# A three-block layer stack on one core: the opening loads in another order, and one norm's statistics one memory pair later

## What was changed

The opening loads are issued in this order: residual tiles 0 to 3, the 96 gain columns of the vectors, weight unit 0, residual tiles 4 to 7, weight unit 1, constants, the other vector columns, units 2 to 7. Each of the first parts has a semaphore of its own. The first sweep takes its first pair through all eight chunks, then the second, with the statistics matmul after the second pair's chunk 2. At the first cross attention the statistics matmul stands behind memory pair 2 instead of in front of it. Some semaphores are shared to make room for the new ones: the matmuls of the cumulative sums and of lambda count on `cols_mm`, and the store of `rows` counts as one more auxiliary load.

```diff
         def ssm_pe(pe):
-            pe.wait_ge(sem["vec_in"], 32)
-            sweep_pe(pe, "b1_0_in", [("ssm_x", 8), ("ssm_x", 9)], 4)
+            for kc in range(8):
+                pe.wait_ge(sem["xg_ready"], 4 * GAIN["b1_0_in"] + kc // 2 + 1)
+                sweep_step_pe(pe, [("ssm_x", 8)], xgt, kc)
+            for kc in range(8):
+                sweep_step_pe(pe, [("ssm_x", 9)], xgt, kc)
+                if kc == 2:
+                    pe.wait_ge(sem["vec_in"], 32)
+                    pre_stats_pe(pe, "b1_0_in")
...
+        def x_half(eng, p):
+            eng.wait_ge(sem["x_in" if p < 2 else "x_rest"], 16)
+
         def ssm_act(act, own):
+            squares_act(act, "b1_0_in", x_half)
             act.wait_ge(sem["vec_in"], 32)
-            act.wait_ge(sem["x_in"], 16)
-            squares_act(act, "b1_0_in", lambda e, p: None)
...
         def ssm_dve(dve, own):
-            dve.wait_ge(sem["vec_in"], 32)
-            dve.wait_ge(sem["x_in"], 16)
+            dve.wait_ge(sem["gains_in"], 16)
             for p in range(4):
+                x_half(dve, p)
                 gain_dve(dve, "b1_0_in", p, g1(0, 0))
             rstd_dve(dve, own, "b1_0_in")
+            dve.wait_ge(sem["vec_in"], 32)
...
                 memory_pe(pe, "xa_k0", 1)
+                memory_pe(pe, "xa_k0", 2)
                 pre_stats_pe(pe, "xa_in0")
-                memory_pe(pe, "xa_k0", 2)
                 memory_pe(pe, "xa_k0", 3)
...
-            sp.dma_start(X[:, :, :], io["x"]).then_inc(sem["x_in"], 16)
-            sp.dma_start(VT[:, :], io["vec"]).then_inc(sem["vec_in"], 16)
-            sp.dma_start(CT[:, :], io["con"]).then_inc(sem["vec_in"], 16)
+            sp.dma_start(X[:, 0:4, :], io["x"][:, 0:4, :]).then_inc(sem["x_in"], 16)
+            sp.dma_start(VT[:, 0:96], io["vec"][:, 0:96]).then_inc(sem["gains_in"], 16)
...
-            for s in range(SLOTS):
+            load(0, 0)
+            sp.dma_start(X[:, 4:8, :], io["x"][:, 4:8, :]).then_inc(sem["x_rest"], 16)
+            load(1, 1)
+            sp.dma_start(CT[:, :], io["con"]).then_inc(sem["vec_in"], 16)
+            sp.dma_start(VT[:, 96:NVEC], io["vec"][:, 96:NVEC]).then_inc(sem["vec_in"], 16)
+            for s in range(2, SLOTS):
                 load(s, s)
```

More of the change, by code:

```diff
@@ L146 @@
     _at += _n
-LOADS = ["wdt", "mem", "pos2", "strict", "p0", "p1", "levels", "pos3", "router"]
+LOADS = ["wdt", "rows", "mem", "pos2", "strict", "p0", "p1", "levels", "pos3", "router"]
 def unit_of(name, p, kc):
@@ L176, in wait @@
         self.eng.wait_ge(self.sem, self.n)
-SEMS = """unit_used vec_in x_in aux_in out_ready own_act own_dve own_pool
+SEMS = """unit_used gains_in vec_in x_in x_rest aux_in out_ready own_act own_dve own_pool
 sq_ready stat_ready var_ready std_ready normed
-dt_mm dt_abs dt_ln dta_ready conv_base xbc_ready cs_mm
+dt_mm dt_abs dt_ln dta_ready conv_base xbc_ready cols_mm
 cb_mm cbm_ready btok_ready dte_in dte_ready xt_mm xdt_ready xde_ready st_mm st_ready
-cs_sent seg_in0 seg_in1 seg_ready ecs_ready e_ready g_ready cp_ready y_mm y_ready
+seg_in0 seg_in1 seg_ready ecs_ready e_ready g_ready cp_ready y_mm y_ready
 sc_mm s_read smax_ready exp_done p_ready pt_mm pts_ready o_mm o_evac
@@ L187 @@
 z_mm zabs_ready zln_ready spm_ready rs_mm rs_read sw_ready so_mm so_evac
-exp_in lam_mm exp_out lam_ready
+exp_in exp_out lam_ready
 hn_sq hn_stat hn_var hn_std hn_out
@@ L806, in ssm_pe @@
                 mm = nc.tensor.matmul(PB[4][0:32, c * P:c * P + P], DTA[:, c, :], upto, start=True, stop=True)
-            mm.then_inc(sem["cs_mm"], 1)
+            mm.then_inc(sem["cols_mm"], 1)
             for s in range(32):
@@ L878, in ssm_act @@
             silu_act(act, 2)
-            act.wait_ge(sem["cs_mm"], 1)
+            act.wait_ge(sem["cols_mm"], 1)
             nc.scalar.activation(CS_ROWS, PB[4][0:32, 0:T], ACT.Identity)
@@ L997, in ssm_dve @@
             x_conv_dve(dve, own, 2)
-            dve.wait_ge(sem["cs_mm"], 1)
+            dve.wait_ge(sem["cols_mm"], 1)
             own(nc.vector.tensor_copy(CS, PB[5][:, 0:64].rearrange("p (c h) -> p c h", c=2)))
@@ L1015, in ssm_pool @@
             pool.dma_start(io["rows"].rearrange("c h t -> h c t"),
-                           CS_ROWS.rearrange("h (c t) -> h c t", c=2)).then_inc(sem["cs_sent"], 16)
-            pool.wait_ge(sem["cs_sent"], 16)
+                           CS_ROWS.rearrange("h (c t) -> h c t", c=2)).then_inc(sem["aux_in"], 16)
+            wait_load(pool, "rows")
             for n in range(2):
@@ L1502, in ffn_pe @@
                 pe.wait_ge(sem["exp_in"], 1)
-                nc.tensor.matmul(PB[6][:, 0:8], ones, LAMP, start=True, stop=True).then_inc(sem["lam_mm"], 1)
+                nc.tensor.matmul(PB[6][:, 0:8], ones, LAMP, start=True, stop=True).then_inc(sem["cols_mm"], 1)
             for p in range(2, 22):
@@ L1526, in ffn_act @@
             if l:
-                act.wait_ge(sem["lam_mm"], 1)
+                act.wait_ge(sem["cols_mm"], 2)
                 nc.scalar.activation(LAME, PB[6][:, 0:8], ACT.Exp).then_inc(sem["exp_out"], 1)
```

## The computation

```
# block 1, layer 0, first mixer: norm, then the input projection of the scan
h   = rmsnorm(x, norm_g)              # x * rsqrt(mean(x^2) + eps) * g
zxd = h @ ssm_in_w                    # columns: z, x/B/C, dt
... conv, scan, gate, norm, out projection, added to x ...
# then cross attention over 256 memory tokens
h   = rmsnorm(x, norm_g)
q   = h @ xa_q_w
k, v = rmsnorm(mem, xa_mem_g) @ xa_kv_w
... softmax(q k) v @ xa_o_w, a feed-forward part, two further blocks, 64 experts ...
```

## Where the time went without the edit

| what | value |
| --- | --- |
| time, median of 3 runs | 3198.08 us (3197.57 to 3202.95) |
| the profiled execution, its own time | 3200.7 us |
| its span in the profile | 3198.9 us |
| TensorE matmul busy | 3125.3 us (98%) |
| VectorE, ScalarE, GpSimd busy | 1258.0, 704.9, 283.4 us |
| mean granted TensorE clock | 0.994 of full speed |
| weight units of 1,024 KB loaded on SyncE's queue | 290 |

### Profiler output for the unedited kernel

The page is one execution under the profiler, slowest core; times in us unless marked ns, Lnnn a source line. Parts: engine busy times, 40 slices in busy tenths (PEclk is TensorE's granted clock), DMA queues, the critical chain, the costliest instruction groups (busy, mean ns, idle before and its releaser), DMA issues.

```text
span 3198.9 us, 44256 instructions
## 1 busy us (share of the span) xinstructions
PE 3125.3 (98%) x18040; PEld 2426.9 (76%) x18040; DVE 1258.0 (39%) x2669; ACT 704.9 (22%) x1252; POOL 283.4 (9%) x240
## 2 busy tenths in 40 slices
PE   8999999999999999999999999999999999999998
PEld 7788899988899888998799988888454455544544
DVE  4622278463478445753357543431211111111111
ACT  3621121252221152102211132420111111111111
POOL 0210011070010100001100013200000000000000
PEclk9999999999999999999999999999999999999999
DMA  6543344433244433443244443235899999999996
GB/s 241 158 145 132 119 158 172 158 119 119 89 176 160 154 119 132 171 164 140 93 179 166 150 158 119 80 133 206 341 428 428 429 429 427 429 429 429 428 429 261
DMA packets 72432, 719.51 MB, mean 225 GB/s; under 512 B 8112, under 2 KB 8112, under 8 KB 10336
## 3 DMA queue, kind: packets, MB, share of 16 engines
q1 hardware_dynamic: 70416, 710.06, 56.0%
q0 software_dynamic: 1872, 7.38, 1.0%
HBM read 716.32 MB, written 1.08 MB: 224 GB/s over the span
## 4 chain that ended last, share of the span: by engine, by line
PE 85%; DMA 9%; DVE 4%; ACT 1%; issue 1%; POOL 0%; SPq 0%; DVEq 0%; POOLq 0%; ACTq 0%
PE bank L285 30%; PE bank L2393 11%; PE bank L3466 10%; DMA weight_ring<-in_experts 9%; PE bank L304 9%; PE bank L1392 8%; PE bank L3497 5%; PE bank L3451 3%; PE bank L3443 2%; PE bank L2691 1%; DVE residual L1137 1%; PE bank L1244 0%; PE bank L1224 0%; PE bank L487 0%; PE bank L1691 0%
## 5 line engine op out<-in xcount | busy, mean ns | idle before, releaser
L285 PE MATMUL bank<-normed_residual,weight_ring 128*128 128x256 f32 x2592 | 577.6, 381 | 0.0
L285 PEld LDWEIGHTS bank<-normed_residual,weight_ring 128*128 128x128 f32 x2592 | 488.9, 190 | 72.6 <-issue 8.7
L285 PE MATMUL bank<-arena,weight_ring 128*128 128x256 f32 x1368 | 303.6, 382 | 4.7 <-ACT arena L1751 3.9
L285 PEld LDWEIGHTS bank<-arena,weight_ring 128*128 128x128 f32 x1368 | 261.3, 192 | 41.6 <-issue 4.8
L3550 DVE TENSOR_TENSOR arena<-bank,arena 128x512 f32<-128x512 f32 x32 | 22.1, 692 | 615.7 <-PE bank L3466 615.7
L3466 PE MATMUL bank<-weight_ring,arena 128*64 128x512 f32 x1024 | 227.7, 593 | 3.1 <-DMA weight_ring<-in_experts 3.1
L3466 PE MATMUL bank<-arena 128*64 128x512 f32 x1024 | 226.6, 595 | 2.7 <-DVE arena L3544 2.7
L304 PE MATMUL bank<-gained_residual,weight_ring 128*128 128x256 f32 x896 | 205.0, 389 | 23.9 <-DVE gained_residual L378 12.0
L3497 PE MATMUL bank<-weight_ring,arena 128*64 128x512 f32 x992 | 219.7, 595 | 0.0
L304 PEld LDWEIGHTS bank<-gained_residual,weight_ring 128*128 128x128 f32 x896 | 174.4, 195 | 51.2 <-DVE gained_residual L378 14.0
L3466 PEld LDWEIGHTS bank<-weight_ring,arena 128*64 128x64 f32 x1024 | 72.5, 137 | 153.0 <-issue 139.0
(11 more groups left out here) (449 smaller groups left out, 4220.3 us busy)
## 6 DMA issues: line engine op xcount, KB each, us to landing
weight_ring<-in_stream SPq DMA_DIRECT2D x290, 1024.0 KB, 4.8
weight_ring<-in_experts SPq DMA_DIRECT2D x126, 2048.0 KB, 18.6
arena<-in_experts SPq DMA_DIRECT2D x66, 2048.0 KB, 18.9
arena<-rows POOLq DMA_DIRECT2D x8, 512.0 KB, 6.7
residual<-in_x SPq DMA_DIRECT2D x1, 1024.0 KB, 4.9
arena<-in_mem POOLq DMA_DIRECT2D x1, 1024.0 KB, 5.3
out<-gained_residual SPq DMA_DIRECT2D x4, 256.0 KB, 2.7
constants<-in_con SPq DMA_DIRECT2D x1, 612.5 KB, 7.2
```

Source lines behind the costliest of these rows:

```text
L285: mm = nc.tensor.matmul(PB[b][:, m * T:m * T + T], l, r, start=(kc == 0), stop=(kc == chunks - 1))
```

## On the chip

The kernel needs nearly the same time, 0.23% less.

The changed kernel took 3193.85 us (median of 14 runs, 3188.21 to 3196.87), beside 3199.51 us for the kernel before (14 runs, 3197.32 to 3203.54). The medians differ by 5.7 us; the ratio on record is 0.9977, or 7.4 us, with an interval of 0.997 to 0.9984, which is 5 to 10 us less. The forecast was 12.6 us less, at 3185.5. The profiled execution took 3194.5 us, its span is 3192.7 us: 6.2 us shorter than the span before.

A forecast was written before the change was run, and what follows sets the result against it. TensorE, busy 98% of the span, was taken to idle in two stretches, the opening being bound by the load queue. 3198.1 - 8.4 (opening) - 4.2 (first cross attention) = 3185.5 us, range 3181.5 to 3190.5.

The forecast's parts named there:

- The cross attention: First cross attention: the statistics matmul's 4.22 us wait for GpSimd's sums goes, nothing new waits; minus 4.2 us.
- The opening: Opening, bound by the load queue: with the new load order the dt matmuls start near 20.1 instead of 28.50; minus 8.4 us.
- the 22 matmuls that now come before the statistics: First sweep: four at 0.51 us and the rest at 0.24 end near 14.1, so the statistics end near 15.1.
- price for a memory pair: First cross attention: a memory pair of about 7.8 us fills the gap; the last, as long, covers 4.7 us to normalisation.
- The first weights: Opening loads: 560 KB instead of 2,185 KB go ahead of unit 0, which lands some 3.8 us earlier, near 7.7.
- The idle gap: Before dt: the ten matmuls left cover only half of the 4.7 us chain, so TensorE idles some 2.5 us.
- The whole program should move by the sum: After both places: everything later is released by what TensorE has used, so 3198.1 - 8.4 - 4.2 = 3185.5 us.
- The way to the other side: Behind the idle gap and dt: lower clock for the next 64 matmuls costs some 17 us, time 3202; slower given 0.02.

## Afterwards

### Why the prediction was wrong

The prediction gave 12.6 us: 8.4 at the opening and 4.2 at the first cross attention. The measured 5 to 10 us come, as far as the runs tell them apart, from the second place: with the statistics moved behind the memory pair and nothing else changed the kernel took 3195.07 us beside 3201.76, ratio 0.9978 (0.9969 to 0.9987), as much as the whole change. With the new opening alone it took 3201.6, ratio 0.9998 (0.9988 to 1.0007). The main cause of the gain is thus that TensorE no longer waits 4.22 us for GpSimd's sums at the first cross attention; most of the forecast gain, the 8.4 us of the opening, was not there to be had.

**The cross attention: right mechanism, too small.** The prediction took away the wait of 4.22 us for GpSimd's sums and said that nothing new would wait. So it was. It left out that the wait also cost TensorE's clock: behind it the granted clock of the kernel before was 0.65 over 3 us and 0.87 over 5 us, 1.7 us of work at the lower level of 1.2 GHz. In both profiled kernels that still wait there the clock fell; in the four without the wait it stayed at 1.00. The place is worth some 6.2 us. The page "TensorE: Matmul & The Clock Gate" of the Trainium skill, section "What's actually happening", calls the throttled level the default that activity releases; the fall behind the wait agrees.

**The opening: the step that failed is the length of the sweep.** The prediction let "the 22 matmuls that now come before the statistics" end near 14.1, four at 0.51 us and the rest at 0.24, which are times of a row in the profile. A float32 matmul is two rows: these 22 are 44 rows and took 11.82 us, until 20.7. So the load queue bounds the opening only up to the first matmul. From there TensorE has 64 rows to work off before dt, the short projection that reads the normed residual, and neither constants nor statistics are what it waits for. Dt began at 26.32 instead of 20.1, 2.18 us earlier than before instead of 8.4. A run with the statistics 12 rows earlier shows what binds: the normed residual was ready two us before dt could use it, and dt started no earlier, at 26.88. The prediction's own price for a memory pair, 7.8 us, is for as many matmuls (16) as a pair of the sweep, and already spoke against 0.24 us for one.

**The first weights: mis-sized by 1.1 us.** They were to land near 7.7 and landed at 8.8. With the 48 KB of gain columns behind them they landed at 7.8, in one execution; so the small load ahead and its place in the queue's order cost about 1 us, where its size had been priced at 0.11.

**The idle gap: forecast 2.5 us before dt, measured 0.43.** With the sweep twice as long, the matmuls left behind the statistics cover most of the chain to the normed residual.

**"The whole program should move by the sum": only where the clock is the same.** The profile after is 8.25 us ahead at the query pairs and 6.2 at the end. From 300 to 700 us the lead stays within 0.05 us. Then 2.1 us go by 760 us, where TensorE waits as long as before, but the granted clock from 690 us on is 0.90 instead of 0.95. With the opening alone 1.75 us of lead at 408 us became 0.60 us of lag by 764, again at 0.90. From there to 2,800 us its lag changes at four places only, near 860, 1,090, 1,970 and 2,250 us, and at each the trace of one or both kernels has a stretch at the lower clock; behind 2,800 us it changes by up to 0.8 us more.

Where the clock falls differs between executions of one kernel: the two fastest runs of the changed kernel (3188.21 and 3188.99 us) had a mean granted clock of 0.996, the others (3192.57 to 3196.87) 0.993 to 0.995. So the clock can hide a gain of two us. An estimate of the work saved: the span of each run times its granted clock is on average 2.3 us less with the opening alone than in the kernel before, and 3.9 us less with the memory pair alone. By this the opening's two us do arrive at the end. But a run's clock is listed to 0.001, which is 3.2 us, and the measured times alone show no gain of the opening, so this stays open; so does whether the new opening itself makes the clock fall more often.

**The way to the other side,** 17 us lost to a lower clock over the 64 matmuls behind dt, did not come: the clock was 0.89 over 30 to 46 us, as before the change over 32 to 48, and in two of the six profiles it stayed at 1.00 there.

### What to carry to other kernels

At the same clock, an engine that is busy all the way can gain no more than the idle time that a change takes from it. Before the first dt matmul TensorE had been idle for 11.5 us, until its first weights came, and for 0.36 us; a forecast that starts it 3.8 us earlier and adds a gap of 2.5 us can't save 8.4. Count the rows of a matmul in the profile against the matmuls in the source before multiplying by a row's mean. And price a wait on TensorE by what the rows behind it take too: 4.22 us of waiting were worth 6.2 at that place.

### What was not expected of the hardware

The first rows of TensorE run at half pace while the view shows a granted clock of 1.00. In the kernel after, by stretches (columns: start and end, us, busy time and count of TensorE's matmuls, its weight loads, VectorE, ScalarE and GpSimd, then granted clock, DMA share, GB/s):

```profile
9.50:11.00 1.50, 1.50 (x5) 1.22 (x4) 0.96 (x4) 0.96 (x2) 0.26 (x1) 1.00 1.01 427
11.00:12.00 1.00, 1.00 (x3) 0.73 (x3) 1.00 (x1) 0.18 (x1) 1.00 (x1) 1.00 1.00 414
...
14.00:15.00 1.00, 1.00 (x7) 0.87 (x6) 0.00 (x0) 0.00 (x0) 0.00 (x0) 1.00 1.08 452
```

Three rows lie in the us from 11, seven in the us from 14. The 1.00 of the first stretches is not a reading: the trace's records of the clock begin only at 13.12 us, with a rise to full, and where no record stands the view counts the clock as full. Up to that rise the rows start 0.43 us apart, behind it 0.22, so the slow ones fit the lower level, 1.2 GHz. All six profiles show the same change of pace, within a row of their first record. The time of the rise differs from execution to execution: with the unchanged opening it came at 15.29 us in one and at 17.01 in another, and the same 36 rows took 8.70 and 9.53 us.

A load of 48 KB in front of a large one cost 0.5 to 1.1 us, four to ten times what its bytes cost at the rate of the large ones.
